# Products whose moving side is a weight read its 512 columns alternately from two halves, and the host stores those weights with even columns in front

## The chip, the cores and the metric

The kernel runs on one core of a Trainium2 chip. The metric is the device time of one execution in microseconds (us), from runs that are not profiled. The profile is that of one further execution, whose span is the time from its first to its last instruction.

## What is computed

Two transformer blocks, one after the other, on 512 tokens of width 1024. All tensors are float32. What matters here are the matrix products with weights:

```
h = rms_norm(x, norm1_g)
proj = einsum('bsd,dc->bsc', h, w_in)          # first block: u, v, val, gate, 512 columns each
...                                            # spatial gating on u, v; gated convolution on val, gate
x = x + einsum('bsc,cd->bsd', mix, w_out)
f = square(relu(einsum('bsd,df->bsf', h, w_ff1)))
x = rms_norm(x + einsum('bsf,fd->bsd', f, w_ff2), final_g)

proj = einsum('bsd,dc->bsc', rmsnorm(x, g_pre_mix), w_in_2)     # second block: nine parts, v_a and v_d among them
...                                            # top-k attention and differential attention
x = x + rmsnorm(einsum('bsc,cd->bsd', mix, w_out_2), g_post_mix)
u = relu(einsum('bsd,df->bsf', rmsnorm(x, g_pre_mlp), w_up_2))
x = x + rmsnorm(einsum('bsf,fd->bsd', u * u, w_down_2), g_post_mlp)
```

## The kernel before

Every engine's program is written out by hand; semaphores order them, and nothing is scheduled by a tool. The weights come as 188 chunks of 128x1024 numbers (512 KB each) in the order of `wstream`, through four slots: SyncE loads a chunk into `raw`, GpSimd (POOL) writes its rounded high part `wh` (L548) and the rest `wl` (L551), and TensorE uses both. The activations are held as a high and a low part too (`xh`, `xl`, in the feed-forward `uh`, `ul`), so that each product is three matmuls in the format float32r: high by high, high by low, low by high. When TensorE is done with a chunk (`chunk_done`), its slot is free for the next split.

A matmul has a stationary side, loaded into the array first (128 columns), and a moving side, whose columns stream through (up to 512). Most products hold a weight block stationary and move the activations (`three`, L749 to L751), with 512, 384 or 256 columns. Two places are the other way round, so that the result comes out with tokens on the partitions:

- `group_natural` (L781 to L783): v of the first block, then v_d and v_a of the second. For each of four chunks, four token blocks and two halves of the chunk, three matmuls of 512 columns; per call 4 x 4 x 2 = 32 of each line.
- `rows_group` (L1425 to L1427, and L1439 to L1441 for the last two chunks of the last call): the down projection of the second block, four calls of 8 chunks. A chunk gives 4 x 2 x 3 = 24 matmuls.

In both, the stationary side is a 128x128 block of `xh`, `xl`, `uh` or `ul`, the moving side is `wh[s][:, ws]` or `wl[s][:, ws]`, 512 neighbouring float32 columns of a slot, and the output is a whole PSUM bank of 512 columns. On the host, `natural` and `down_rows` lay out the chunks of these two places; the other chunks go through `tiles`, `down` and others. After the last matmul of a row block, VectorE and ScalarE finish that block, and the results are stored.

Of the kernel before, what the change touches and what calls it, by code (L numbers as in the profile page):

```python
# [32 lines left out]
P = 128  # L33
# [144 lines left out]
def pairs_of(run):  # L178

    first = sum(count for _, _, count in PAIR_RUNS[:run])  # L180
    return range(first, first + PAIR_RUNS[run][2])
# [17 lines left out]
def tile_pair(p):  # L199

    return PAIR_RUNS[run_of(p)][1] + 2 * place_in(p)
# [17 lines left out]
def build(nc, a):  # L219
    ctx = ExitStack()  # L220
    with ctx:
# [8 lines left out]
        def sb(name, shape, dt=F32):  # L230
            offset = place[0]
            place[0] += size(shape) + (-size(shape)) % 32
            return at(name, shape, dt, offset)
# [7 lines left out]
        xh = sb("xh", [P, KT, S], F32R)  # L241
        xl_at = place[0]
        xl = sb("xl", [P, KT, S], F32R)
        raw = [sb(f"raw{i}", [P, 1024]) for i in range(SLOTS)]
        wh_at = place[0]
        wh = [sb(f"wh{i}", [P, 1024], F32R) for i in range(SLOTS)]
        wl_at = place[0]
        wl = [sb(f"wl{i}", [P, 1024], F32R) for i in range(SLOTS)]
        uh_at = place[0]
        uh = sb("uh", [P, FH, S], F32R)  # L250
        ul_at = place[0]
        ul = sb("ul", [P, FH, S], F32R)
# [39 lines left out]
        half = FH // 2 * S * 4  # L292
# [50 lines left out]
        bank = [ctx.enter_context(nc.psum_tensor(f"bank{i}", [P, S], F32)) for i in range(8)]  # L343
# [401 lines left out]
        def _(pe):  # L745
            mm = nc.tensor.matmul

            def three(out, wh_, wl_, mh, ml, start, stop):
                mm(out, wh_, mh, start=start, stop=False)  # L749
                mm(out, wh_, ml, start=False, stop=False)  # L750
                return mm(out, wl_, mh, start=False, stop=stop)  # L751

            def chunk_transposed(s, out, mh, ml, operand=None, tiles0=0, start=True, stop=True, hooks={},
                                 tokens=slice(0, S)):

                for k in range(8):
                    if operand is not None:
                        pe.wait_ge(operand[0], operand[1] + k + 1)
                    ks = slice(k * P, k * P + P)  # L760
                    last = three(out, wh[s][:, ks], wl[s][:, ks], mh[:, tiles0 + k, tokens], ml[:, tiles0 + k, tokens],
                                 start and k == 0, stop and k == 7)
                    if k in hooks:
                        hooks[k]()
                last.then_inc(chunk_done, 1)

            def group_natural(n0, b0, before, between=()):

                for j in range(4):  # L770
                    s = (n0 + j) % SLOTS
                    pe.wait_ge(split_ready, n0 + j + 1)
                    for t in range(TB):
                        out = bank[(b0 + t) % 4][:]
                        ts = slice(t * P, t * P + P)
                        if j == 0:
                            pe.wait_ge(evacuated, before + t + 1)
                        for kk in range(2):
                            k = 2 * j + kk
                            ws = slice(kk * 512, kk * 512 + 512)  # L780
                            mm(out, xh[:, k, ts], wh[s][:, ws], start=k == 0, stop=False)  # L781
                            mm(out, xh[:, k, ts], wl[s][:, ws], start=False, stop=False)  # L782
                            last = mm(out, xl[:, k, ts], wh[s][:, ws], start=False, stop=k == 7)  # L783
                        if j == 3 and t < 3:
                            last.then_inc(natural_done, 1)
                    last.then_inc(chunk_done, 1)
                    for stage in between[j:j + 1]:
                        stage()
# [193 lines left out]
            for m in range(4):  # L982
                n = C_U + m
# [32 lines left out]
            def out1_heads(o, ks):  # L1016

                for k in ks:
                    c, i = divmod(3 * o + k, 8)
                    n = C_OUT1 + 4 + c  # L1020
                    pe.wait_ge(split_ready, n + 1)
                    if k == 0:
                        pe.wait_ge(evacuated, E_OUT1 + o + 5)
                    pe.wait_ge(mixb_low, k + 1)
                    ws = slice(i * P, i * P + P)
                    last = three(bank[o % 4][:], wh[n % SLOTS][:, ws], wl[n % SLOTS][:, ws],
                                 uh[:, 4 + k], ul[:, 4 + k], k == 0, k == 2)
                    if 3 * o + k in (5, 15, 23):
                        last.then_inc(chunk_done, 1)
                    elif k == 2:  # L1030
                        last.then_inc(part_done, 1)

            def out1_last(o):

                n = C_OUT1 + 7
                if o == 0:
                    pe.wait_ge(split_ready, n + 1)
                    pe.wait_ge(mixb_low, 4)
                if o == 3:
                    pe.wait_ge(evacuated, E_OUT1 + 2 * KT)  # L1040
                if o >= 4:
                    pe.wait_ge(xl_ready, KT + o - 3)
                ws = slice(o * P, o * P + P)
                last = three(bank[X1_BANKS[o % 4]][:], wh[n % SLOTS][:, ws], wl[n % SLOTS][:, ws], uh[:, 7], ul[:, 7],
                             True, True)
                last.then_inc(chunk_done if o == 7 else part_done, 1)
# [181 lines left out]
            for t in range(1, TB):  # L1228
                last = nc.tensor.transpose(bank[6][:, t * 32:t * 32 + 32], tmp[3][64:96, t * P:t * P + P],
                                           ident[64:96, 64:96])  # L1230
# [5 lines left out]
            project(C_KD + 3, 12)  # L1236
            group_natural(C_VD, 1, E_P2 + 9)
            group_natural(C_VA, 1, E_VD)

# [158 lines left out]
            def rows_group(n0, h, d):  # L1399

                tail = 6 if h and d else 8
                last_pair = pairs_of(2 + h)[-1]
                order = ROW_ORDER[h < d]
                for j in range(tail):
                    n = n0 + j
                    s = n % SLOTS
                    pe.wait_ge(split_ready, n + 1)
                    if j == 0 and d == 1:
                        pe.wait_ge(evacuated, E_FF2 + (h + 1) * FH)
                    for t in order:  # L1410
                        ts = slice(t * P, t * P + P)
                        out = bank[t if d else 4 + t][:]
                        if j == d == 0:
                            if t == 0:
                                pe.wait_ge(part_added, 5 * last_pair + 3 + 2 * h)
                            elif t == 1:
                                pe.wait_ge(ul_ready, tile_pair(last_pair))
                            else:
                                pe.wait_ge(sum_ready, 4 * last_pair + 4)
                        for kk in range(2):  # L1420
                            f = 2 * j + kk
                            ws = slice(kk * 512, kk * 512 + 512)
                            if d == 0 and t == 0:
                                pe.wait_ge(ul_ready, 2 * FH + h * FH + f + 1)
                            mm(out, uh[:, f, ts], wh[s][:, ws], start=f == 0, stop=False)  # L1425
                            mm(out, uh[:, f, ts], wl[s][:, ws], start=False, stop=False)  # L1426
                            last = mm(out, ul[:, f, ts], wh[s][:, ws], start=False, stop=f == 15)  # L1427
                        if j == 7 and t != order[-1]:
                            last.then_inc(rows_done, 1)
                    last.then_inc(chunk_done, 1)  # L1430
                for t in range(TB):
                    ts = slice(t * P, t * P + P)
                    for j in range(tail, 8):
                        s = (n0 + j) % SLOTS
                        pe.wait_ge(split_ready, n0 + j + 1)
                        for kk in range(2):
                            f = 2 * j + kk
                            ws = slice(kk * 512, kk * 512 + 512)
                            mm(bank[t][:], uh[:, f, ts], wh[s][:, ws], start=False, stop=False)  # L1439
                            mm(bank[t][:], uh[:, f, ts], wl[s][:, ws], start=False, stop=False)  # L1440
                            last = mm(bank[t][:], ul[:, f, ts], wh[s][:, ws], start=False, stop=f == 15)  # L1441
                    if tail < 8:
                        last.then_inc(rows_done, 1)

# [1538 lines left out]
```

## Time and profile before

| | |
|---|---|
| time, median of 3 runs | 1122.12 us (1122.1 to 1122.13) |
| span of the profiled execution | 1120.9 us |
| TensorE busy (matmuls) | 1110.7 us, 99% |
| weight loads, beside the matmuls | 940.3 us, 84% |
| VectorE, ScalarE, GpSimd busy | 704.8, 401.7 and 681.6 us |
| DMA | 115.54 MB, mean 103 GB/s |
| mean granted TensorE clock | 0.999 of full speed |

The profiled execution's own time stands here as its span; the median of the runs is 1.2 us longer. Matmuls are pipelined: the duration shown for one (0.39 us at 512 columns) overlaps with the next, so what a matmul costs is read from the starts of neighbours, or from a chain, where each has only its own part.

### The profile page before, as it was taken

To read this page: it belongs to the slowest core of one execution; us is meant where nothing else is said; L and a number is where in the kernel's file an instruction comes from. 1 tells how busy PE (TensorE), PEld (TensorE's weight loads), DVE (VectorE), ACT (ScalarE), POOL (GpSimd) and SP (SyncE) were. 2 spreads that over 40 slices of the span, in tenths; PEclk is the share of its full clock that TensorE was granted. 3 is DMA by queue.
4 is the path that set the end of the run, shared out by engine and by line. 5 is a ranking of instruction groups with operands and counts; after the bars stand their busy time and mean duration, and the time that the engine had idled before them with its cause. 6 is when DMAs were issued, how large, how long until landed. Compare 5 with 4: busy or idle time off the path is not lost.

```text
span 1120.9 us, 17261 instructions
## 1 busy us (share of the span) xinstructions
PE 1110.7 (99%) x6163; PEld 940.3 (84%) x6163; DVE 704.8 (63%) x1381; ACT 401.7 (36%) x817; POOL 681.6 (61%) x460
## 2 busy tenths in 40 slices
PE   8999999999999999999999999999999999999997
PEld 6888888998889998888778777677899888999886
DVE  5999778850158853547789777666887113885023
ACT  5156566530015531120202346645665000554012
POOL 7879946586636686667456433135847763558662
PEclk9999999999999999999999999999999999999999
DMA  7321222342213342334343221112224822235412
GB/s 253 131 87 64 75 81 89 112 133 94 94 61 111 113 151 96 107 98 132 113 129 98 84 87 58 38 58 75 76 76 138 183 94 69 86 111 179 160 57 75
DMA packets 52251, 115.54 MB, mean 103 GB/s; under 512 B 21840, under 2 KB 22480, under 8 KB 52176
## 3 DMA queue, kind: packets, MB, share of 16 engines
q1 hardware_dynamic: 31200, 105.40, 28.3%
q10 hardware_dynamic: 20976, 9.15, 3.4%
q8 instruction: 46, 0.75, 0.3%
q14 instruction: 29, 0.24, 0.1%
HBM read 105.09 MB, written 4.19 MB: 97 GB/s over the span
## 4 chain that ended last, share of the span: by engine, by line
PE 96%; ACT 1%; DVE 1%; DMA 0%; issue 0%; SPq 0%; ACTq 0%; DVEq 0%
PE bank L749 21%; PE bank L751 20%; PE bank L750 20%; PE bank L1425 5%; PE bank L1427 5%; PE bank L1426 5%; PE bank L781 2%; PE bank L783 2%; PE bank L782 2%; PE bank L1260 2%; PE bank L822 1%; PE bank L1274 1%; PE bank L832 1%; PE bank L823 1%; PE bank L1214 1%; PE bank L1298 1%
## 5 line engine op out<-in xcount | busy, mean ns | idle before, releaser
L551 POOL TENSOR_TENSOR wl<-raw,wh 128x1024 fp32r<-128x1024 f32 x140 | 337.1, 2408 | 11.7
L548 POOL TENSOR_SCALAR wh<-raw 128x1024 fp32r<-128x1024 f32 x139 | 149.1, 1073 | 258.6 <-PE bank L751 144.0
L749 PE MATMUL bank<-xh,wh 128*128 128x512 f32 (+2 forms) x672 | 234.5, 349 | 0.0
L751 PE MATMUL bank<-xh,wl 128*128 128x512 f32 (+2 forms) x672 | 229.4, 341 | 0.0
L750 PE MATMUL bank<-xl,wh 128*128 128x512 f32 (+2 forms) x672 | 229.1, 341 | 0.0
L749 PEld LDWEIGHTS bank<-xh,wh 128*128 128x128 f32 x672 | 126.8, 189 | 29.1 <-issue 16.6
L1659 ACT ACTIVATE wh<-bank 128x512 fp32r<-128x512 f32 x96 | 52.2, 596 | 253.1 <-DVE bank L2338 109.7
L751 PEld LDWEIGHTS bank<-xh,wl 128*128 128x128 f32 x672 | 126.8, 189 | 14.2
L750 PEld LDWEIGHTS bank<-xl,wh 128*128 128x128 f32 x672 | 126.9, 189 | 12.6 <-issue 0.2
L749 PE MATMUL bank<-uh,wh 128*128 128x512 f32 x288 | 112.8, 392 | 0.0
L751 PE MATMUL bank<-uh,wl 128*128 128x512 f32 x288 | 112.1, 389 | 0.0
L750 PE MATMUL bank<-ul,wh 128*128 128x512 f32 x288 | 112.1, 389 | 0.0
L750 PE MATMUL bank<-t_low,wh 128*128 128x256 f32 x384 | 107.6, 280 | 0.0
L751 PE MATMUL bank<-t_high,wl 128*128 128x256 f32 x384 | 107.3, 280 | 0.0
L749 PE MATMUL bank<-t_high,wh 128*128 128x256 f32 x384 | 107.3, 279 | 0.0
L1426 PE MATMUL bank<-wl,uh 128*128 128x512 f32 x240 | 93.4, 389 | 0.0
L1427 PE MATMUL bank<-wh,ul 128*128 128x512 f32 x240 | 93.4, 389 | 0.0
L1425 PE MATMUL bank<-wh,uh 128*128 128x512 f32 x240 | 93.4, 389 | 0.0
L1986 DVE TENSOR_TENSOR bank<-bank,rb 128x512 f32<-128x512 f32 x16 | 11.2, 699 | 111.4 <-PE bank L751 111.4
L2353 DVE TENSOR_TENSOR wl<-bank,wh 128x512 fp32r<-128x512 f32 x96 | 63.2, 682 | 25.5 <-ACT wh L1659 25.0
L685 POOL TENSOR_SCALAR wh<-raw 128x512 fp32r<-128x512 f32 x24 | 14.9, 620 | 102.7 <-PE bank L751 90.0
L749 PEld LDWEIGHTS bank<-t_high,wh 128*128 128x128 f32 x384 | 72.8, 189 | 0.0
(378 smaller groups left out, 2283.2 us busy)
## 6 DMA issues: line engine op xcount, KB each, us to landing
raw<-wstream SPq DMA_DIRECT2D x188, 512.0 KB, 3.5
x<-xT SPq DMA_DIRECT2D x8, 256.0 KB, 4.8
x4rows<-x_rows ACTq DMA_DIRECT2D x4, 512.0 KB, 9.1
out<-x4rows SPq DMA_DIRECT2D x8, 256.0 KB, 2.1
qd<-ropey ACTq DMA_DIRECT2D x16, 64.0 KB, 2.2
kd<-ropey ACTq DMA_DIRECT2D x16, 64.0 KB, 2.1
qa<-ropey SPq DMA_DIRECT2D x16, 64.0 KB, 2.0
ka<-ropey SPq DMA_DIRECT2D x16, 64.0 KB, 2.0
```

The costliest lines, as they stand in the source:

```text
L548: nc.gpsimd.tensor_scalar(wh[c][:], raw[c][:], 1.0, 1.0, ALU.mult, ALU.mult).then_inc(high_ready, 1)
L551: nc.gpsimd.tensor_tensor(wl[c][:], raw[c][:], wh[c][:].bitcast(F32), ALU.subtract).then_inc(split_ready, 1)
L749: mm(out, wh_, mh, start=start, stop=False)
L750: mm(out, wh_, ml, start=False, stop=False)
L751: return mm(out, wl_, mh, start=False, stop=stop)
L781: mm(out, xh[:, k, ts], wh[s][:, ws], start=k == 0, stop=False)
L782: mm(out, xh[:, k, ts], wl[s][:, ws], start=False, stop=False)
L1425: mm(out, uh[:, f, ts], wh[s][:, ws], start=f == 0, stop=False)
L1426: mm(out, uh[:, f, ts], wl[s][:, ws], start=False, stop=False)
L1427: last = mm(out, ul[:, f, ts], wh[s][:, ws], start=False, stop=f == 15)
L1659: A(wh[slot_of(p, role)][:, 512 * part:512 * part + 512], bank[7 - made % 2][:], ACT.Copy).then_inc(sum_rounded, 1)
L2353: V.tensor_tensor(wl[slot][:, at], bank[7 - made % 2][:], wh[slot][:, at].bitcast(F32), ALU.subtract).then_inc(sum_ready, 1)
```

## The change

In the two places where a weight moves, the slice of 512 columns is no longer read in order of address. `in_turn` turns it into a pattern of 256 steps with two columns each: the first column of the lower half, the first of the upper half, the second of the lower half, and so on. Neighbours in the stream are then 256 float32 columns (1 KB) apart in the slot. The host stores each 512 columns of these chunks with the 256 even ones in front and the 256 odd ones behind, so the stream meets them in the same order as before, and the output columns are the same. Each side of a chunk's size, its DMA, its split on GpSimd, the stationary sides, the outputs, the semaphores and the order of instructions on every engine are as before; no instruction is added or taken away.

```diff
+            def in_turn(ap):
+
+                return ap.rearrange("p (half n) -> p n half", half=2)
+
...
                             ws = slice(kk * 512, kk * 512 + 512)
-                            mm(out, xh[:, k, ts], wh[s][:, ws], start=k == 0, stop=False)
-                            mm(out, xh[:, k, ts], wl[s][:, ws], start=False, stop=False)
-                            last = mm(out, xl[:, k, ts], wh[s][:, ws], start=False, stop=k == 7)
+                            high, low = in_turn(wh[s][:, ws]), in_turn(wl[s][:, ws])
+                            mm(out, xh[:, k, ts], high, start=k == 0, stop=False)
+                            mm(out, xh[:, k, ts], low, start=False, stop=False)
+                            last = mm(out, xl[:, k, ts], high, start=False, stop=k == 7)
...
-                            mm(out, uh[:, f, ts], wh[s][:, ws], start=f == 0, stop=False)
-                            mm(out, uh[:, f, ts], wl[s][:, ws], start=False, stop=False)
-                            last = mm(out, ul[:, f, ts], wh[s][:, ws], start=False, stop=f == 15)
+                            high, low = in_turn(wh[s][:, ws]), in_turn(wl[s][:, ws])
+                            mm(out, uh[:, f, ts], high, start=f == 0, stop=False)
+                            mm(out, uh[:, f, ts], low, start=False, stop=False)
+                            last = mm(out, ul[:, f, ts], high, start=False, stop=f == 15)
...
+    def halves_in_turn(w):
+
+        return w.reshape(*w.shape[:-1], 256, 2).swapaxes(-1, -2).reshape(w.shape)
+
     def natural(w):
 
-        return w.reshape(4, 2, P, 512).transpose(0, 2, 1, 3).reshape(4, P, 1024)
+        return halves_in_turn(w.reshape(4, 2, P, 512)).transpose(0, 2, 1, 3).reshape(4, P, 1024)
...
     def down_rows(w):
 
-        return w.reshape(2, 8, 2, P, 2, 512).transpose(0, 4, 1, 3, 2, 5).reshape(2, 16, P, 1024)
+        return halves_in_turn(w.reshape(2, 8, 2, P, 2, 512)).transpose(0, 4, 1, 3, 2, 5).reshape(2, 16, P, 1024)
```

L1439 to L1441 are edited in the same way.

## Rows read from the trace of the kernel before

**Rows 1.** The page's head, engine totals, and the clock in 40 slices.

```profile
span 1120.9 us, 17261 instructions
PE 1110.7 (99%) x6163; PEld 940.3 (84%) x6163; DVE 704.8 (63%) x1381; ACT 401.7 (36%) x817; POOL 681.6 (61%) x460
PEclk9999999999999999999999999999999999999999
```

**Rows 2.** The page's chain that ended last, shares of the span by line.

```profile
PE bank L749 21%; PE bank L751 20%; PE bank L750 20%; PE bank L1425 5%; PE bank L1427 5%; PE bank L1426 5%; PE bank L781 2%; PE bank L783 2%; PE bank L782 2%; PE bank L1260 2%; PE bank L822 1%; PE bank L1274 1%; PE bank L832 1%; PE bank L823 1%; PE bank L1214 1%; PE bank L1298 1%
```

**Rows 3.** Busy time by engine in the four stretches where weights move.

```profile
core 0: us, PE busy (x) PEld busy (x) DVE busy (x) ACT busy (x) POOL busy (x), PEclk, DMA share, GB/s
53.47:77.21 23.74, 23.74 (x109) 19.20 (x108) 23.60 (x41) 12.84 (x19) 17.55 (x11) 1.00 0.27 90
570.72:614.48 43.76, 43.76 (x194) 36.05 (x192) 43.62 (x124) 4.83 (x7) 27.68 (x16) 1.00 0.32 99
861.05:948.10 87.05, 87.05 (x387) 72.09 (x386) 18.48 (x27) 5.61 (x10) 52.01 (x32) 1.00 0.47 121
1027.39:1114.45 87.06, 87.06 (x386) 71.91 (x384) 15.28 (x24) 11.25 (x25) 51.59 (x31) 1.00 0.30 104
```

**Rows 4.** TensorE's groups by line and shape: count, busy us, mean ns.

```profile
L1425 PE MATMUL bank<-wh,uh 128*128 128x512 f32 x240 | 93.4, 389 | 0.0
...
L781 PE MATMUL bank<-wh,xh 128*128 128x512 f32 x96 | 38.0, 395 | 0.0
...
L1439 PE MATMUL bank<-wh,uh 128*128 128x512 f32 x16 | 6.2, 389 | 0.0
```

**Rows 5.** Timeline, start and duration in us: ends of the last stretch, weights moving.

```profile
1027.39 0.39 PE L1425 MATMUL bank<-wh,uh 128*128 128x512 f32 x1
1027.62 0.40 PE L1426 MATMUL bank<-wl,uh 128*128 128x512 f32 x1
...
1113.99 0.39 PE L1440 MATMUL bank<-wl,uh 128*128 128x512 f32 x1
1114.22 0.39 PE L1441 MATMUL bank<-wh,ul 128*128 128x512 f32 x1
```

**Rows 6.** Timeline, activations moving, 512 columns: first and last of 13 neighbours.

```profile
299.74 0.39 PE L750 MATMUL bank<-ul,wh 128*128 128x512 f32 x1
...
302.46 0.39 PE L750 MATMUL bank<-ul,wh 128*128 128x512 f32 x1
```

**Rows 7.** Timeline, activations moving, 256 columns: first and last of 8 neighbours.

```profile
840.40 0.28 PE L751 MATMUL bank<-t_high,wl 128*128 128x256 f32 x1
...
841.19 0.28 PE L749 MATMUL bank<-xh,wh 128*128 128x256 f32 x1
```

**Rows 8.** The chain in order of time: plain float32 matmuls of 512 columns.

```profile
41.85 0.86 PE bank L919 x2
...
59.07 1.04 PE bank L902 x2
```

**Rows 9.** The page's costliest groups: GpSimd's two passes over a chunk.

```profile
L551 POOL TENSOR_TENSOR wl<-raw,wh 128x1024 fp32r<-128x1024 f32 x140 | 337.1, 2408 | 11.7
L548 POOL TENSOR_SCALAR wh<-raw 128x1024 fp32r<-128x1024 f32 x139 | 149.1, 1073 | 258.6 <-PE bank L751 144.0
```

**Rows 10.** The end of the chain in order of time.

```profile
1114.38 0.24 PE bank L1441
1114.68 0.57 issue
...
1117.80 0.60 DVE x4rows L2900
```

More of the change, by code:

```diff
@@ L1438, in rows_group @@
                             ws = slice(kk * 512, kk * 512 + 512)
-                            mm(bank[t][:], uh[:, f, ts], wh[s][:, ws], start=False, stop=False)
-                            mm(bank[t][:], uh[:, f, ts], wl[s][:, ws], start=False, stop=False)
-                            last = mm(bank[t][:], ul[:, f, ts], wh[s][:, ws], start=False, stop=f == 15)
+                            high, low = in_turn(wh[s][:, ws]), in_turn(wl[s][:, ws])
+                            mm(bank[t][:], uh[:, f, ts], high, start=False, stop=False)
+                            mm(bank[t][:], uh[:, f, ts], low, start=False, stop=False)
+                            last = mm(bank[t][:], ul[:, f, ts], high, start=False, stop=f == 15)
                     if tail < 8:
```

## The prediction

> **What bounds the kernel now.** I read the page's totals first: TensorE is busy for 1110.7 of 1120.9 us, and its granted clock is in the top tenth in all 40 slices [rows 1]. The chain that ended last says the same by line: the six lines L781 to L783 and L1425 to L1427 hold about 21% of the span (three times 5% and three times 2%), and no other engine has a share worth naming [rows 2]. So a change to how fast these matmuls stream goes straight into the time, if nothing else becomes the limit.
>
> Then I looked at the stretches where weights move, one by one [rows 3]: v of the first block, v_d and v_a of the second, and the two halves of the down projection. In each of them TensorE's busy time equals the length of the stretch, at a clock of 1.00. There is no idle time in them that a slower matmul could use up, and none that a faster one would run into at once. The stretches add up to 241.61 us; a few matmuls of other lines lie in the first of them.
>
> The count of matmuls that the change touches comes from the groups by line and shape [rows 4]: 240 of L1425, 96 of L781 and 16 of L1439, and the same numbers again for the two neighbours of each line. That is 3 x (240 + 96 + 16) = 1056.
>
> What one of them costs is not its duration of 0.39 us, which overlaps with the next, but the distance of starts. In the last stretch the first starts at 1027.39 and the 384th at 1114.22 [rows 5]: 86.83 us over 383 distances, 0.2267 us each. All 1056 therefore cost 239.4 us, which fits the 241.61 us. Where activations move, 12 distances take 2.72 us, again 0.2267 [rows 6]; with 256 columns, 7 distances take 0.79 us, 0.113 each [rows 7]. So the price goes with the number of columns, whichever tile moves: about 2.26 columns per ns, close to one per clock at 2.4 GHz (512 would take 0.2133 us).
>
> **The change, part by part.**
>
> *The host's layout, the DMAs, the splits.* A chunk has the same bytes, and the split works number by number. GpSimd needs 1.073 + 2.408 = 3.48 us for a chunk [rows 9], while TensorE spends 24 x 0.2267 = 5.44 us on one of the down projection. That cover only grows if the matmuls get slower, and at 24 x 0.2133 = 5.12 us it would still hold if they got faster. I put all of this at nothing.
>
> *The moving read.* This is the one term. Each matmul now takes its columns from two places 1 KB apart in turn, so no two neighbours of the stream are neighbours in memory. No matmul in the trace has such a moving side; the price must be bounded.
>
> - From below, a gain is not excluded by any row. The distance is 0.2267 where 512 columns at 2.4 GHz make 0.2133, so 0.0134 us of each matmul is something else. If the new order took that away, it would give back 1056 x 0.0134 = 14.1 us.
> - Zero is the price if the read port hands out any two columns as easily as two neighbours.
> - A doubling is the price if two neighbouring columns now come with one access and two distant ones need two. The stream would then move one column per clock at 1.2 GHz, 512 / 1.2 = 0.427 us, or, if the 0.0134 us doubles as well, 2 x 0.2267 = 0.453 us. The trace does have a stream at this lower pace: two plain float32 matmuls of 512 columns take 0.86 us in the chain, 0.43 each [rows 8]. They run at this pace for another reason, their format, with neighbouring columns, but they show what such a stream costs on this core, and that nothing else is added to it.
> - The dearest 512 columns that the chain shows in a pair are 0.52 us each (1.04 for two of L902) [rows 8]; that would be 1056 x (0.52 - 0.2267) = 310 us. A still higher price, such as three times the present one, has no row, but no row excludes it.
>
> Between ends this far apart I take the doubling. The reason is in the rate: float32r is the only format in the trace that moves 4-byte columns at 2.26 per ns, which is two of them per clock of 1.2 GHz, the pace at which the plain float32 rows take one. Reading pairs of neighbours together is the simplest way to such a rate, and the new order breaks every pair. I take the middle of the two doubled values, 0.440 us. This is an estimate from rows 5 and 8.
>
> The Trainium skill speaks against this change. Its page "SBUF — State Buffer", section "Door 1: The DMA port swizzle (why `[64,N]` ≈ `[32,N]`)", says that SBUF is organised in lines of 16 bytes, that a line must be hit at least twice in a row to hide the memory's latency, and that each step to another line costs something. By that rule, four neighbouring float32 columns share a line now, and every column is a new line after the change. The page gives no price for a matmul, and no run shown here has such a read. By the rule the sum would be slower by an amount that it leaves open; by rows 6 alone, where the tile and its place make no difference to the distance, the sum would be zero.
>
> *What follows from it.* Each matmul takes 0.440 - 0.2267 = 0.2133 us more, and 1056 of them 225.3 us. All of it is on the path: in the four stretches nothing but TensorE ends last [rows 3]. VectorE's and ScalarE's work on a finished bank starts later by the same amount, and so do the loads and splits of later chunks, whose slots open later; they have more time, not less. After the last matmul, the tail of some 4 us, from 1114.38 to the end of L2900 at 1118.4 [rows 10], moves as a whole.
>
> The sum: the span goes from 1120.9 to 1346.2 us. The median of the runs, 1122.12, lies 1.2 us above the span, and so I forecast 1347 us. The likeliest case's own range is 1333 us (1056 x 0.200 = 211 us more, at 0.427) to 1362 us (239.4 us more, at 0.453).
>
> **The rivals.**
>
> *No change.* The port serves two columns per clock from anywhere. For it: the distance is the same for all tiles and both kinds of moving side [rows 5, 6], so no trace of a dependence on the address is seen. Against it: all these reads are of neighbours, so they can't tell. Time: 1122 us.
>
> *Faster.* The 0.0134 us that each matmul takes beyond its columns is a hitch of the moving read, of the sort that two requests in a row to the same part of the memory would give, and reading from two halves in turn avoids it. For it: the excess goes with the columns (0.113 against 256 / 2.4 = 0.107, about 6% in both sizes) [rows 5, 7], as a hitch in the stream would, and the plain float32 pair at half the pace shows almost none (0.43 against 0.427) [rows 8]. Against it: nothing ties the excess to addresses. It decides from the point where a column of the new order costs less than 0.443 ns (0.2267 us over 512). Time at most 14.1 us lower: 1108 us.
>
> *Slower by another amount.* If only some of the switches cost, say a quarter more in all, it is 1056 x 0.0567 = 60 us and 1182 us. If a lone access costs more than half the pace, say three times the present distance, it is 1056 x 0.453 = 479 us and 1601 us.
>
> **How the numbers follow.** The doubling 0.58, no change 0.18, faster 0.10, slower by less than the doubling 0.07, slower by more 0.07. The forecast is that of the doubling, 1347 us. The range must leave out no more than 2 in 10: it drops the faster case and the dearer one (0.17 together) and reaches from no change, with its 0.2% below, to just above the doubling: 1120 to 1365 us. A measurement of this kernel can tell a difference of about 0.2% (2.2 us) from none. Faster by more than that has 0.10, within it 0.18, and slower 0.58 + 0.07 + 0.07 = 0.72.
>
> **What the profile after would show.** Right would be: the distance of starts at L1425 to L1427 (under their new line numbers) at 0.43 to 0.45 us, that of the 512-column products with activations moving still 0.2267, the two stretches of the down projection some 169 us long instead of 87, TensorE busy in them without a gap, GpSimd idle for longer before its splits, and the rest of the program unmoved. A distance of 0.2267 after the change would show that pairs of neighbours are not what makes the pace; one of about 0.214 that the excess lies in the order of addresses. Wrong in another way: a distance that varies from matmul to matmul, which would point to contention rather than to a price per column, or a granted clock below 1.00 in the stretches, which would change the price of every matmul there and after.

## The result: faster, 1114.84 us

The changed kernel takes 1114.84 us (median of 4 runs, 1114.7 to 1114.96), against 1122.12 us before. The ratio is 0.9934, with a 95% interval of 0.992 to 0.9948: 7.3 us (0.7%) faster, where 225 us more were forecast. The profiled execution took 1114.74 us, with a span of 1113.0 us.

The page's totals and the chain that ended last, after the change (lines of the code are 4 to 7 further down: L749 to L751 are now L753 to L755, L781 to L783 are L786 to L788, L1425 to L1427 are L1431 to L1433):

```profile
span 1113.0 us, 17261 instructions
PE 1101.2 (99%) x6163; PEld 943.8 (85%) x6163; DVE 709.3 (64%) x1381; ACT 401.6 (36%) x817; POOL 681.5 (61%) x460
...
PEclk9999999999999999999999999999999999999999
...
PE 84%; DVE 11%; ACT 1%; ACTq 1%; issue 1%; DMA 0%; SPq 0%; DVEq 0%
PE bank L753 19%; PE bank L754 19%; PE bank L755 19%; PE bank L1433 5%; PE bank L1432 5%; PE bank L1431 5%; DVE bank L2101 3%; DVE work L2602 2%; DVE max L2595 2%; PE bank L1265 2%; ACTq L1763 1%; PE bank L827 1%; PE bank L1279 1%; PE bank L837 1%; PE bank L828 1%
```

Against [rows 1, 2]: TensorE is busy for 9.5 us less, at the same clock. L786 to L788 have left the chain's largest shares, and VectorE, which had none worth naming, now holds 11% of it, at L2101, L2602 and L2595. The last two are in the top-k search, which runs beside the products of v_d and v_a.

The timeline of the last stretch where weights move, to set beside [rows 5] (start and duration in us):

```profile
1023.28 0.38 PE L1431 MATMUL bank<-wh,uh 128*128 128x512 f32 x1
1023.49 0.38 PE L1432 MATMUL bank<-wl,uh 128*128 128x512 f32 x1
...
1105.72 0.38 PE L1447 MATMUL bank<-wl,uh 128*128 128x512 f32 x1
1105.94 0.38 PE L1448 MATMUL bank<-wh,ul 128*128 128x512 f32 x1
```

From 1023.28 to 1105.94 there are 383 distances in 82.66 us: 0.2158 us each, against 0.2267. That is 0.0109 us less for a matmul, and 0.0025 us above the 0.2133 that 512 columns take at 2.4 GHz. The four stretches, as in [rows 3]:

```profile
core 0: us, PE busy (x) PEld busy (x) DVE busy (x) ACT busy (x) POOL busy (x), PEclk, DMA share, GB/s
53.54:76.90 23.36, 23.22 (x111) 19.56 (x110) 23.22 (x40) 12.47 (x18) 17.43 (x11) 1.00 0.29 91
571.28:612.73 41.45, 41.45 (x193) 36.10 (x191) 41.35 (x117) 4.81 (x7) 27.42 (x16) 1.00 0.34 103
861.08:943.96 82.88, 82.88 (x386) 72.58 (x385) 18.28 (x27) 5.59 (x10) 51.53 (x32) 1.00 0.51 128
1023.28:1106.16 82.88, 82.88 (x386) 72.39 (x384) 16.32 (x24) 11.04 (x24) 51.00 (x31) 1.00 0.32 109
```

1056 matmuls at 0.0109 us less would be 11.5 us; the span is 7.9 us shorter. Where the other 3.6 us went can be read from the starts. The down projection begins at 861.08, and it began at 861.05 before: of what v, v_d and v_a had gained, nothing was left by then. Its two stretches are 82.88 us instead of 87.05 and 87.06, 8.4 us together, and what follows the last matmul takes some 0.4 us longer, to the span's end. The first part, 288 x 0.0109 = 3.1 us, was taken back, most of it in waits of TensorE that the trace names (total us, times, longest):

```profile
PE bank L974 <- DVE tmp L2047: 1.5, 1, 1.5
PE bank L1265 <- DVE soft L2653: 1.3, 1, 1.3
PE bank L916 <- DVE tmp L1993: 0.9, 1, 0.9
PE bank L893 <- DVE rn L2041: 0.6, 1, 0.6
```

The first and the last stood there before, as waits for the same instructions. New are 0.9 us behind v (L916, the mixing of tokens, waits for VectorE's `tmp`) and 1.3 us behind v_d and v_a (L1265, attention scores, waits for VectorE's `soft`), 2.2 us together. VectorE was busy for 23.60 of 23.74 us and 43.62 of 43.76 us in those two stretches [rows 3]: it had no room to become earlier. In the chain after the change, it is mostly VectorE's work from 54.35 us to the start of the mixing (L916), at 102.51 us, and from 576.49 us to that of the scores (L1265), at 620.82 us.

### The profile page after: what moved, and what is told of

The parts are those of the page before. It is cut to its first block, busy times and chain, and to the rows that moved or that the text cites. A ratio compares the mean times of both kernels' runs of the same rounds, so it can differ in the third digit from the quotient of the medians.

```text
span 1113.0 us, 17261 instructions
## 1 busy us (share of the span) xinstructions
PE 1101.2 (99%) x6163; PEld 943.8 (85%) x6163; DVE 709.3 (64%) x1381; ACT 401.6 (36%) x817; POOL 681.5 (61%) x460
## 2 busy tenths in 40 slices
DMA packets 52251, 115.54 MB, mean 104 GB/s; under 512 B 21840, under 2 KB 22480, under 8 KB 52176
## 4 chain that ended last, share of the span: by engine, by line
PE 84%; DVE 11%; ACT 1%; ACTq 1%; issue 1%; DMA 0%; SPq 0%; DVEq 0%
PE bank L753 19%; PE bank L754 19%; PE bank L755 19%; PE bank L1433 5%; PE bank L1432 5%; PE bank L1431 5%; DVE bank L2101 3%; DVE work L2602 2%; DVE max L2595 2%; PE bank L1265 2%; ACTq L1763 1%; PE bank L827 1%; PE bank L1279 1%; PE bank L837 1%; PE bank L828 1%
## 5 line engine op out<-in xcount | busy, mean ns | idle before, releaser
L551 POOL TENSOR_TENSOR wl<-raw,wh 128x1024 fp32r<-128x1024 f32 x140 | 336.2, 2401 | 11.7
L548 POOL TENSOR_SCALAR wh<-raw 128x1024 fp32r<-128x1024 f32 x139 | 149.0, 1072 | 252.1 <-PE bank L755 145.5
L753 PE MATMUL bank<-xh,wh 128*128 128x512 f32 (+2 forms) x672 | 234.6, 349 | 0.0
L755 PE MATMUL bank<-xh,wl 128*128 128x512 f32 (+2 forms) x672 | 229.4, 341 | 0.0
L753 PEld LDWEIGHTS bank<-xh,wh 128*128 128x128 f32 x672 | 126.8, 189 | 29.4 <-issue 16.9
L755 PEld LDWEIGHTS bank<-xh,wl 128*128 128x128 f32 x672 | 126.8, 189 | 14.3
L753 PE MATMUL bank<-uh,wh 128*128 128x512 f32 x288 | 112.8, 391 | 0.0
L755 PE MATMUL bank<-uh,wl 128*128 128x512 f32 x288 | 112.1, 389 | 0.0
L755 PE MATMUL bank<-t_high,wl 128*128 128x256 f32 x384 | 107.3, 280 | 0.0
L753 PE MATMUL bank<-t_high,wh 128*128 128x256 f32 x384 | 107.3, 279 | 0.0
L1432 PE MATMUL bank<-wl,uh 128*128 128x512 f32 x240 | 91.0, 379 | 0.0
L1433 PE MATMUL bank<-wh,ul 128*128 128x512 f32 x240 | 91.0, 379 | 0.0
L1431 PE MATMUL bank<-wh,uh 128*128 128x512 f32 x240 | 91.0, 379 | 0.0
L753 PEld LDWEIGHTS bank<-t_high,wh 128*128 128x128 f32 x384 | 72.8, 189 | 0.0
```

The source lines that it names most:

```text
L548: nc.gpsimd.tensor_scalar(wh[c][:], raw[c][:], 1.0, 1.0, ALU.mult, ALU.mult).then_inc(high_ready, 1)
L551: nc.gpsimd.tensor_tensor(wl[c][:], raw[c][:], wh[c][:].bitcast(F32), ALU.subtract).then_inc(split_ready, 1)
L1431: mm(out, uh[:, f, ts], high, start=f == 0, stop=False)
L1432: mm(out, uh[:, f, ts], low, start=False, stop=False)
L1433: last = mm(out, ul[:, f, ts], high, start=False, stop=f == 15)
```

## The experiments

Of the prediction its rival "faster" remains: something in the moving read goes with the order of addresses. For the 3.6 us that are missing, the theory is that VectorE took most of them back. The mechanism of the forecast, pairs of neighbours read together, is refuted by the distance itself. What the hitch is, the 0.0134 us of a matmul in order beyond its 512 columns, was open. Where no range or interval is given, a kernel was run once.

**Which part brought the gain.** Each run takes the change out of one place, with its host layout.

```diff
-                            high, low = in_turn(wh[s][:, ws]), in_turn(wl[s][:, ws])     # group_natural: down_only
+                            high, low = wh[s][:, ws], wl[s][:, ws]
...
-                            high, low = in_turn(wh[s][:, ws]), in_turn(wl[s][:, ws])     # rows_group, twice: natural_only
+                            high, low = wh[s][:, ws], wl[s][:, ws]
```

> Only the down projection's 768 matmuls read in turn; v, v_d and v_a (288) read in order, with their old layout. In the profile after the change a matmul in turn starts 0.2158 us after the one before it, against 0.2267: 0.0109 us less, 8.4 us for 768 and 3.1 us for 288. Theory A (the gain of v, v_d and v_a is taken back by waits for VectorE in the stages behind them, the down projection's is kept whole): about 1122.1 - 8.4 = 1113.7 us, as fast as the whole change or up to 1 us faster. Rival B (all stretches keep their part, and the missing 4 us are lost in the down projection or at the end): 1122.1 - 4.5 = 1117.6 us.

> Only v, v_d and v_a (288 matmuls) read in turn; the down projection reads in order. Theory A (their 3.1 us are taken back by VectorE): 1122 us, within 0.5 us of before, with TensorE waiting about 1 us for VectorE behind each of the two places. Rival B (they keep their part): 1122.1 - 3.1 = 1119 us.

Measured: the down projection alone takes 1114.51 us (ratio to before 0.993, interval 0.9914 to 0.9947), as fast as the whole change. v, v_d and v_a alone take 1122.18 us (0.9998, 0.9989 to 1.0008). In this second run their distance is 0.216 us, and TensorE's waits have the two of above, beside those that stood there before:

```profile
PE bank L974 <- DVE tmp L2047: 1.5, 1, 1.5
PE bank L1265 <- DVE soft L2653: 1.3, 1, 1.3
PE bank L916 <- DVE tmp L1993: 0.9, 1, 0.9
```

Theory A is shown: 288 of the 1056 edited matmuls are faster and bring nothing, since VectorE ends last beside them.

**What in the order makes the price.** Each of the next runs replaces the pattern of `in_turn`, and the host's layout with it, in all 1056 matmuls; the product stays the same.

```diff
-                return ap.rearrange("p (half n) -> p n half", half=2)
+                return ap.rearrange("p (half n two) -> p n half two", half=2, two=2)      # pairs
+                return ap.rearrange("p (half n four) -> p n half four", half=2, four=4)   # quads
+                return ap.rearrange("p (q n) -> p n q", q=4)                              # quarters
+                return ap.rearrange("p (n two) -> p two n", two=2)                        # step2
+                return ap.rearrange("p (b half n) -> p b n half", half=2, n=2)            # near2; n=4 near4, n=16 near16
+                return ap.rearrange("p (half n two) -> p two n half", half=2, two=2)      # far2
```

> Two neighbouring columns from the lower half, two from the upper half, and so on, with the host's layout to match, in the same 1056 matmuls. Theory C (the hitch comes when the stream asks the same stretch of memory twice in a row, column by column): half of the neighbours are in order again, so about half of the gain, a distance near 0.221 us and 1118 us. Rival D (the stream only has to leave its stretch of memory now and then): the whole gain, 0.216 us and 1114.8 us. Rival E (it is a price per switch that the old forecast expected and that single columns happen to hide): slower than 0.216 in some other way.

> The stream's order within every four neighbouring columns is first, third, second, fourth; host's layout to match, the same 1056 matmuls. 
> One column from each of the four quarters (128 columns apart) in turn; host's layout to match, the same 1056 matmuls. Two counters (4, 128), as in the change. Theory G (two streams; each of them now jumps between two quarters with every column): about as dear as by pairs, 0.33 us, 1236 us, or dearer. Theory H (only a third counter costs): 0.216 us, 1114.8 us.

> The 256 even columns of the slot first, then the 256 odd ones; host's layout to match, the same 1056 matmuls. Two counters (256, 2), the stream's neighbours 8 bytes apart. Theory G: each of the two streams steps by 16 bytes with every column and hits each 16 bytes once: as dear as by pairs, 0.33 us, 1236 us. Theory H: 0.216 to 0.227 us, 1115 to 1122 us.

> Four neighbouring columns (16 bytes) from the lower half, four from the upper half, in turn; host's layout to match, the same 1056 matmuls. Three counters (4, 2, 64). Theory G: each of the two streams hits every 16 bytes twice, as when the columns are read in order: 0.227 us, 1122 us. Theory H: the third counter steps 64 times rather than 128, half of the extra: (0.333 + 0.216) / 2 = 0.275 us, 1174 us.

> Of every eight neighbouring columns (32 bytes), one from the first four and one from the second four in turn; host's layout to match, the same 1056 matmuls. Each of the stream's two halves (its odd and its even columns) then reads four neighbours in 16 bytes before it goes on, as in the change, but the two are only 16 bytes apart. Theory G (each half pays per 16 bytes that it opens, and 64 of them a matmul are hidden): 0.216 us, 1115 us. Theory J (what helps is that the stream switches between distant parts of the memory): no gain, 0.227 us, 1122 us.

> The same with runs of sixteen: of every 32 neighbouring columns (128 bytes), one from the first sixteen and one from the second in turn. Theory G: 0.216 us, 1115 us. Theory J: 0.227 us if 64 bytes are not far enough, 0.216 if they are; together with the run with runs of four this gives the distance from which it helps.

> One column from each half in turn as in the change, but first all even columns of both halves and then all odd ones, in the same 1056 matmuls; host's layout to match. Each of the stream's two interleaved halves now hits 16 bytes twice before it goes on, as in order, and twice as often in all as in the change. Theory G by count (256 openings a matmul cost what they cost in order): 0.227 us, 1122 us. Theory M (what costs is that both halves of the stream open the same 16 bytes at the same time, which doesn't happen here): 0.216 us, 1114.8 us.

Three of the readings from the timelines, the first by pairs, the second with runs of four (near4), the third with runs of two (near2):

```profile
900.46 0.50 PE L1431 MATMUL bank<-wh,uh 128*128 128x512 f32 x1
900.79 0.50 PE L1432 MATMUL bank<-wl,uh 128*128 128x512 f32 x1
901.12 0.50 PE L1433 MATMUL bank<-wh,ul 128*128 128x512 f32 x1
901.46 0.50 PE L1431 MATMUL bank<-wh,uh 128*128 128x512 f32 x1
```

```profile
880.05 0.38 PE L1432 MATMUL bank<-wl,uh 128*128 128x512 f32 x1
880.26 0.38 PE L1433 MATMUL bank<-wh,ul 128*128 128x512 f32 x1
880.48 0.38 PE L1431 MATMUL bank<-wh,uh 128*128 128x512 f32 x1
880.70 0.38 PE L1432 MATMUL bank<-wl,uh 128*128 128x512 f32 x1
```

```profile
880.12 0.39 PE L1432 MATMUL bank<-wl,uh 128*128 128x512 f32 x1
880.34 0.39 PE L1433 MATMUL bank<-wh,ul 128*128 128x512 f32 x1
880.57 0.39 PE L1431 MATMUL bank<-wh,uh 128*128 128x512 f32 x1
880.79 0.39 PE L1432 MATMUL bank<-wl,uh 128*128 128x512 f32 x1
```

Three distances take 1.00 us in the first, 0.65 us in the second and 0.67 us in the third. All orders in one table. The distance is the mean over L1431 to L1433 in the down projection. The openings are worked out, not measured: take the stream's odd and even columns as two streams, and count how often each goes on to another 16 bytes than its last column had, for both together.

| run | the stream's columns | openings | distance, us | time, us |
|---|---|---|---|---|
| before | 0 1 2 3 4 5 | 256 | 0.2267 | 1122.12 |
| the change | 0 256 1 257 2 258 | 128 | 0.2158 | 1114.84 |
| near4 | 0 4 1 5 2 6 3 7, 8 12 | 128 | 0.2158 | 1115.98 |
| near16 | 0 16 1 17 2 18 | 128 | 0.2158 | 1114.42 |
| near2 | 0 2 1 3, 4 6 5 7 | 256 | 0.2267 | 1122.44 |
| far2 | 0 256 2 258 4 260, then odd | 256 | 0.2267 | 1122.88 |
| quads | 0 1 2 3, 256 257 258 259 | 256 | 0.250 | 1146.23 |
| quarters | 0 128 256 384, 1 129 | 512 | 0.273 | 1173.99 |
| pairs | 0 1, 256 257, 2 3 | 512 | 0.333 | 1235.83 |
| step2 | 0 2 4 6, then odd | 512 | 0.453 | 1361.33 |

Of the theories on the run by pairs, C and D forecast a gain and fall; E had only the sign, and that a switch as such costs is refuted by the change itself. Theory H (the number of counters in the pattern) falls at once: near2 and near4 have three counters as pairs has, and near4 is as fast as the change. Theory J (distant parts of the memory) falls with near4, whose two places are 16 bytes apart. Theory M falls with far2, where the two streams never meet. Theory G holds where it says most: 128 openings take 0.2158 us in all three orders, near and far, and 256 take 0.2267 in three of four. The size of the unit follows from the same runs, if the count is right: with units of 8 bytes near2 would open half as many as the order of addresses and be faster, and it is not; with units of 32 bytes near4 would open as many as the order of addresses and be no faster, and it is. G gives the gain, and not the prices above the order of addresses. At 512 openings the distance is anywhere from 0.273 to 0.453 us, where it forecast 0.33, and quads takes 0.250 at 256. Orders in which each of the two streams returns to places that it left (pairs, quads, quarters) and the one in which it strides on (step2) have prices of their own, which stay open. So the two streams are a count that fits six of the ten orders, and not a mechanism that was seen.

The Trainium skill, page "SBUF — State Buffer", section "Door 1: The DMA port swizzle (why `[64,N]` ≈ `[32,N]`)", has lines of 16 bytes, and by the count above these runs agree with that size. It asks for at least two hits on a line; here two hits for each of the two interleaved streams leave 0.0109 us a matmul, and four do away with it. By a reading of one stream, the rule would have made the change dear, as the prediction had it; measured, the change is cheaper.

**Is it the weight load beside it?** Three kernels change only the stationary side of the down projection.

```diff
-                            mm(out, uh[:, f, ts], wh[s][:, ws], start=f == 0, stop=False)
+                            mm(out, uh[:, f, t::4], wh[s][:, ws], start=f == 0, stop=False)       # stationary4
+                            mm(out, uh[:, f, t * P:t * P + 1].to_broadcast([P, P]), wh[s][:, ws], start=f == 0, stop=False)   # stationary0
+                            mm(out, uh[:, f, t::4], high, start=f == 0, stop=False)               # turn_stationary4, on the change
```

> The kernel before, with all moving sides in order; in the 768 matmuls of the down projection the stationary side takes every fourth token (16 bytes apart) of the 512 instead of 128 neighbours, so its weight load opens 128 times 16 bytes and not 32. The rows of the last product then belong to other tokens, so what is added to them is not the reference's. Theory K (the 0.0109 us are a collision of the moving read with the weight load that runs beside it): the distance grows, by up to three times 0.0109, to 0.26 us, up to 1147 us. Theory G (the moving side alone sets it): 0.2267 us and 1122 us, as long as the load still fits beside the matmul.

> The kernel before, moving sides in order; in the down projection's 768 matmuls the stationary side is one token's column 128 times over, so its load reads one place. What the last product adds is then not the reference's. Theory K (the 0.0109 us are a collision with the weight load): the distance falls to about 0.216 us, 1114 us. Theory G (the moving side alone): 0.2267 us, 1122 us.

> The change, and the down projection's stationary side takes every fourth token, as in the run without the change where the distance was 0.235 us; the rows of the last product belong to other tokens again. Theory K (what a load costs the matmul beside it adds up with the moving side's own reads): some of the 0.0083 us appears here too, 0.216 to 0.225 us, 1115 to 1121 us. Theory G with spare room (the moving side read in turn leaves free the accesses that the load needs): 0.216 us, 1114.8 us.

Measured: every fourth token gives 0.235 us and 1129.24 us with the moving side in order, and 0.238 us and 1131.03 us with it in turn. One token 128 times over gives 0.226 us at L1425 and 0.234 at L1426 and L1427, 1126.19 us. The groups of weight loads (busy us, mean ns, and after the bar the idle time before them), one of the kernel before, two of the first of the three runs, and one of the run with one token:

```profile
L1426 PEld LDWEIGHTS bank<-wl,uh 128*128 128x128 f32 x240 | 45.1, 188 | 9.3
```

```profile
L1426 PEld LDWEIGHTS bank<-wl,uh 128*128 128x128 f32 x240 | 74.3, 310 | 0.0
L1427 PEld LDWEIGHTS bank<-wh,ul 128*128 128x128 f32 x240 | 74.3, 310 | 0.0
```

```profile
L1425 PEld LDWEIGHTS bank<-wh,uh 128*128 128x128 f32 x231 | 43.4, 188 | 10.6
```

With its columns 16 bytes apart the load takes 310 ns instead of 188 and has no idle time before it: it seems to set the pace now, and the order of the moving side no longer brings a gain. These two runs say nothing about the hitch. The run with one token speaks against theory K: none of its lines comes near 0.216 us. It does not settle it, because its load takes 188 ns as before and so is not shown to be a lighter one, and why two of its three lines got slower by 0.007 us stays open. What is shown is that the order of the moving side alone, beside the same loads, makes the difference between 0.2158 and 0.2267 us.

**Can activations have the gain too?** The products with activations moving are in order and take 0.2267 [rows 6].

```diff
+                    high, low, to = by_pairs(high), by_pairs(low), by_pairs(out)                  # out_pairs, in chunk_transposed
...
+                    A(in_turn(uh[:, f % FH]), in_order(pair_buffer(p, i)), ACT.Square).then_inc(uh_ready, 1)   # uh_in_turn, first block
...
+                    if mh is uh:                                                                  # uh_in_turn and down1_turn
+                        high, low = in_turn(high), in_turn(low)
...
+                out, row = in_order(bank[4 + k % 2][:]), in_turn(x[:, k])                         # down1_turn, in scaled_down
+                link(mul(out, out, in_turn(rb[:])))
+                V.tensor_tensor(row, out, row, ALU.add).then_inc(down_out, 1)
```

> As after the change, and besides 1440 matmuls with activations moving, those of 512 tokens in chunk_transposed, read by pairs from both halves of the tokens and write their output bank by pairs in the same order, so that every output stands where it stood. If reading by pairs has the gain (rival D) and writing by pairs costs nothing: 0.216 us for these too, up to 1440 x 0.0109 = 15.7 us less than the changed kernel, 1099 us, less what waits for other engines take back. If writing a bank by pairs from two places costs (theory F): a distance above 0.227 us for them, doubled at 0.43 us, which would be up to 290 us more.

> The change, and besides the first block's feed-forward activations (uh and ul, 768 matmuls with 512 tokens moving, three for each of 256 blocks) are stored by halves, even tokens in front, by the ScalarE and VectorE instructions that write them, and read in turn, so that the outputs stand in order. Theory G, if the scattered writes are hidden: 0.0109 us less for each of the 768, 8.4 us less than the change, 1106.5 us. If the scattered writes cost ScalarE and VectorE more than TensorE's products hide (their 128x512 writes now take 0.63 and 0.69 us, once each per 24 matmuls or more), the gain is less, or the kernel slower than the change by the difference.

> The change, and besides the first block's 768 down-projection matmuls with activations moving read uh and ul in turn, which stay stored in order; the output's tokens then come in another order, and the 16 pairs of VectorE instructions that scale a bank and add it to x read rb and x, and write x, in turn. TensorE: 768 x 0.0109 = 8.4 us less. VectorE: scattered writes took 1.14 us instead of 0.69 in the run before; 16 pairs at 0.45 us more each are some 7 to 14 us, in stretches of 80 and 90 us in which it is busy for 15 and 38 us, so they are hidden but for the last one or two, about 1 us. Expected 1114.8 - 8.4 + 1 = 1107.5 us. Rival: if PE's wait for a bank or VectorE's longer tail takes it back as it did for the scattered writes of uh and ul, 1114 us.

Reading and writing by pairs takes 1263.65 us, at 0.328 to 0.340 us a matmul: the price that pairs have on the reading side; what writing by pairs costs can't be told from it. Storing uh and ul by halves gives the 768 matmuls 0.216 us, and yet 1115.11 us (0.9934, 0.9921 to 0.9948), no better than the change. Two groups between 190 and 480 us, first of the change and then of this run, and the longest of TensorE's waits in this run there:

```profile
L2405 DVE TENSOR_TENSOR ul<-bank,uh 128x512 fp32r<-128x512 f32 x24 | 16.5, 688 | 13.3 <-ACT bank L1688 13.3
...
L1682 ACT ACTIVATE uh<-sq 128x512 fp32r<-128x512 f32 x12 | 7.6, 633 | 0.4
```

```profile
L2421 DVE TENSOR_TENSOR ul<-bank,uh 128x512 fp32r<-128x512 f32 x24 | 27.3, 1136 | 20.9 <-ACT bank L1698 20.9
...
L1690 ACT ACTIVATE uh<-sq 128x512 fp32r<-128x512 f32 x12 | 13.9, 1155 | 0.4
```

```profile
PE bank L757 <- DVE ss L2408: 1.6, 1, 1.6
```

The scattered writes take 1136 and 1155 ns where the same ones took 688 and 633 ns, in the stretches where VectorE and ScalarE prepare the next operands, and TensorE waits there. The two down projections take 4.2 and 4.1 us less than in the change. But from the end of the work before it (151.78 us, against 151.02) TensorE needs 2.6 us more to the start of the first (242.54, against 239.17), and from its end (324.64, against 325.42) 6.0 us more to the start of the second (410.20, against 404.96): what was gained is lost again. TensorE's waits that the trace names there, all for VectorE, are 3.2 us of these 8.6; the rest comes in steps of some 0.3 us at the first matmul of a product, and no instruction is named for it.

The last kernel leaves uh and ul in order, reads them in turn, and lets the order come right where VectorE adds the bank to x. It takes 1106.18 us (1105.23 to 1107.45), a ratio of 0.9857 to before (0.9841 to 0.9874): 8.7 us better than the change, which fits the 8.4 us of 768 matmuls. VectorE's groups beside the first block's down projection, first of the change and then of this run:

```profile
L2410 DVE TENSOR_TENSOR x<-bank,x 128x512 f32<-128x512 f32 x16 | 11.1, 692 | 0.6
...
L1993 DVE TENSOR_TENSOR bank<-bank,rb 128x512 f32<-128x512 f32 x16 | 11.2, 700 | 111.3 <-PE bank L755 111.3
```

```profile
L2418 DVE TENSOR_TENSOR x<-bank,x 128x512 f32<-128x512 f32 x16 | 18.0, 1127 | 0.6
...
L2000 DVE TENSOR_TENSOR bank<-bank,rb 128x512 f32<-128x512 f32 x16 | 11.3, 707 | 100.2 <-PE bank L759 100.2
```

The sum, which reads and writes x in turn, takes 1127 ns instead of 692; the scaling, which only reads rb in turn, takes 707 instead of 700. It is the same price as in the run before, but for 16 instructions only, and VectorE has 100 us of idle time in front of them. This is the fastest of all the kernels here.

## Why the prediction was wrong

**The bound** was right for matmuls at 0.2267 us or slower: TensorE, at a granted clock of 1.00, set the time in these stretches. The distance of the other 512-column products is unchanged at 0.227 us, and so are the DMAs (115.54 MB), the splits (2401 and 1072 ns, against 2408 and 1073) and the clock.

**The step that failed** is that of the moving read: "two neighbouring columns now come with one access and two distant ones need two", and with it "the new order breaks every pair". It put 0.2133 us more on each matmul, and the matmul became 0.0109 us shorter: 0.2158 us, where 0.440 was forecast. The rate of 2.26 columns per ns was rightly read, but it does not need neighbours: in the change no two columns in a row are neighbours, and the rate is 2.37. The runs fit two streams, one of the odd and one of the even columns, each with its own 16 bytes at hand. By that count each of the two, in order, uses only two of the four columns that it opens; in turn, each reads its own half straight through and uses all four. The plain float32 rows [rows 8], on which the price of 0.43 us rested, have that pace for another reason, as the text said, and so they were no evidence for a doubling.

**The rival that came true** is "faster". It forecast at most 14.1 us from 1056 x 0.0134; the matmuls gave back 11.5, since 0.0025 us of each stay. That the excess goes with the columns was less well founded than it looked: [rows 7] are a quick part of their timeline. Its last row is

```profile
842.49 0.28 PE L751 MATMUL bank<-xh,wl 128*128 128x256 f32 x1
```

and from 841.19 to there 11 distances take 1.30 us, 0.118 each. Over the whole trace the median at 256 columns is 0.119 us, which is 0.012 more than the columns make and about the excess at 512. Weight loads are busy without a gap in such stretches (70.00 of 70.00 us from 330 to 400), so these rows could not tell an excess per column from one per matmul. The reason that the rival gave did not hold either: its two requests to the same part of the memory are not what costs, since near4 has the whole gain with two places only 16 bytes apart. By the count above it is the hits on 16 bytes.

**"There is no idle time ... none that a faster one would run into at once"** was wrong for the first two stretches. VectorE's busy time stood in the same rows, at 23.60 of 23.74 us and 43.62 of 43.76 us, and it took back the 3.1 us of v, v_d and v_a. The text looked at GpSimd's cover for a faster matmul, and not at VectorE's. The tail after the last matmul moved as a whole, as forecast, but for 0.4 us.

**The chances** gave 0.72 to slower, out of a mechanism that no row showed, and the range from 1120 to 1365 us left out the case that came. With both ends of the price unknown and one row (the excess) that pointed downward, the doubling should not have been given more than half.

## What to carry to other kernels

When two neighbours of a float32r stream come from two places, each read straight on, the matmul loses most of its hitch (0.2158 us instead of 0.2267); but other orders of the same 512 columns take up to 0.453 us. Try the order on the chip before laying out data for it, and count hits per 16 bytes for odd and even columns apart; the count told the faster orders from the others here, and not how slow the slow ones are. A stretch in which another engine is busy from end to end gave nothing here for a faster TensorE; where the order must be put right again, let the engine with idle time do it, and prefer that it reads in the new order (707 ns instead of 700 here), since writing in it costs more (1127 instead of 692).

## What was not expected of the hardware

- Float32r matmuls of 512 columns take 0.2267 us in order and 0.2158 us where, by the count above, each of two interleaved streams has four hits per 16 bytes; the extremes of the orders tried are 0.2158 and 0.453 us, for the same bytes.
- A weight load of 128 float32 columns 16 bytes apart takes 0.310 us instead of 0.188 beside matmuls of 512 columns, whose distance is then 0.235 us.
- VectorE and ScalarE write 512 columns alternately to two places 1 KB apart in 1127 to 1155 ns instead of 633 to 692 ns. VectorE reads an operand from SBUF in that order in 707 instead of 700 ns.
